# Input sums of the split products all on VectorE, chunks that open with their first product, and the last gating ahead of the sample group's value sums

## The edit

VectorE makes the T4 sum too, right behind the other three, and the low parts move into stage 0, behind the score minima. Tables and order on ScalarE follow (T4 before T1), and in stage 0 the product on T4 comes before that on T1. In every stage TensorE begins with the first block product; the value products of a pair go behind the first product of the next stage, then the scores. In the last stage two value sums move ahead into the stage, the last gating goes ahead of the remaining ones, and GpSimd multiplies by rstd before its sixth product with probabilities; in the last two stages it makes five of these products (three and two) instead of six.

```diff
@@ -56,6 +56,7 @@
 N_GEMM = N_TILES - (ATT1 - ATT0)
 HALF, SUB = TT // 2, TT // 4
 BLOCKS = 8
+FIRST_ORDER = (1, 2, 3, 4, 6, 5, 7, 8)
 
 PAR = {}
 _at = 0
@@ -280,10 +281,10 @@
 
             return t.rearrange("p (k n) -> p k n", k=2)
 
-        T3, T2, T1, T4 = range(4)
-        t_raw_x = [by_k(t) for t in (mixT[:, 0, :], t_sums[:, TT:2 * TT], zT[:, 9, :], zT[:, 10, :])]
-        t_high_x = [by_k(t) for t in (mixT_r[:, 1, :], t_sums_r[:, 0:TT], x_r[:, 0:TT], x_r[:, TT:2 * TT])]
-        t_low_x = [by_k(t) for t in (mixT_r[:, 0, :], t_sums_r[:, TT:2 * TT], z_r[:, TT:2 * TT], z_r[:, 2 * TT:3 * TT])]
+        T3, T2, T4, T1 = range(4)
+        t_raw_x = [by_k(t) for t in (mixT[:, 0, :], t_sums[:, TT:2 * TT], zT[:, 10, :], zT[:, 9, :])]
+        t_high_x = [by_k(t) for t in (mixT_r[:, 1, :], t_sums_r[:, 0:TT], x_r[:, TT:2 * TT], x_r[:, 0:TT])]
+        t_low_x = [by_k(t) for t in (mixT_r[:, 0, :], t_sums_r[:, TT:2 * TT], z_r[:, 2 * TT:3 * TT], z_r[:, TT:2 * TT])]
         x_11 = by_k(x_ring[:, 0, :])
 
         def quarters(t):
@@ -301,6 +302,10 @@
         def banks(s):
 
             return ((0, 2, 1), (1, 0, 2), (2, 1, 0))[s % 3]
+
+        def nth(s, b):
+
+            return BLOCKS * s + (FIRST_ORDER.index(b) + 1 if s == 0 else b)
 
         def gn(m):
 
@@ -666,8 +671,11 @@
             pe.wait_ge(kv_done, 3)
             pe.wait_ge(q_done, 2)
 
-            def values():
-
+            def values(p):
+
+                pe.wait_ge(pT_done, p * 4 + 4)
+                if p > 0:
+                    pe.wait_ge(c_done, p)
                 for t in range(2):
                     for mt in range(MT):
                         for hh in range(2):
@@ -726,64 +734,96 @@
                 def sums(t):
                     return t_high_x[t][:, :, sub], t_low_x[t][:, :, sub]
...
+                def first():
+                    pe.wait_ge(slow_done, 7 * p + 1)
+                    if s == 0:
+                        pe.wait_ge(z_used, 3 * ATT0 - 2)
+                    else:
+                        pe.wait_ge(ev_done, 4 * s - 2)
+                    block(bx, W1, xa, True).then_inc(pr_done, 1)
+                def second():
+                    pe.wait_ge(slow_done, 7 * p + 2)
+                    if s == 0:
+                        pe.wait_ge(z_used, 3 * ATT0 - 1)
+                        pe.wait_ge(xlo_done, KT - XG + 1)
+                    else:
+                        pe.wait_ge(ev_done, 4 * s)
+                    block(bz, W7, sums(T3), True).then_inc(pr_done, 1)
+                def third():
+                    pe.wait_ge(slow_done, 7 * p + 3)
+                    pe.wait_ge(seed_done, s + 1)
+                    if s == 0:
+                        pe.wait_ge(xlo_done, KT - XG + 2)
+                    block(by, W6, sums(T2), False).then_inc(pr_done, 1)
+                def fourth():
+                    pe.wait_ge(slow_done, 7 * p + 4)
+                    pe.wait_ge(seed_done, s + 1)
+                    block(bx, W2, xc, False)
+                    pe.wait_ge(plow_done, 2 * p + 1)
+                    plain(bx, 0, a).then_inc(pr_done, 1)
+                def fifth():
+                    pe.wait_ge(slow_done, 7 * p + 5)
+                    pe.wait_ge(kept_done, 3 * s + 2)
+                    if s == 0:
+                        pe.wait_ge(xlo_done, KT - XG + 4)
+                    block(by, W5, sums(T1), False).then_inc(pr_done, 1)
+                def sixth():
+                    pe.wait_ge(slow_done, 7 * p + 6)
+                    pe.wait_ge(kept_done, 3 * s + 1)
+                    if s == 0:
+                        pe.wait_ge(xlo_done, KT - XG + 3)
+                    block(bz, W4, sums(T4), False)
+                    pe.wait_ge(plow_done, 2 * p + 2)
+                    plain(bz, 1, a).then_inc(pr_done, 1)
+                def turn():
+                    for t in range(2):
+                        pe.wait_ge(pn_done, s * 4 + (2 + 2 * t))
+                        if s == 5 and t == 0:
+                            pe.wait_ge(sp_exp, 1)
+                        for n in range(4):
+                            last = pe.transpose(ps[:, 5 + t, n * P:(n + 1) * P],
+                                                probs[:, (4 * t + n) * P:(4 * t + n + 1) * P], ident[:, :])
+                        last.then_inc(pTp_done, 1)
+                def seventh():
+                    pe.wait_ge(slow_done, 7 * p + 7)
+                    if s == 0:
+                        turn()
+                    pe.wait_ge(kept_done, 3 * s + 3)
+                    block(bx, W3, xb, False)
+                    if s > 0:
+                        turn()
+                    plain(bx, 0, b).then_inc(pr_done, 1)
+                first()
+                if u == 0 and s > 0:
+                    values(p - 1)
+                scores(s)
                 if s == 0:
...
+                    second()
+                    third()
+                    fourth()
+                    sixth()
+                    fifth()
                 else:
...
+                    second()
+                    third()
+                    fourth()
+                    fifth()
+                    sixth()
+                seventh()
                 plain(by, 1, b).then_inc(pr_done, 1)
...
             for s in range(NCH):
                 stage(s)
+            values(NPAIR - 1)
             def gates(j, g):
@@ -1075,10 +1115,10 @@
                         act.wait_ge(pr_done, (2 * p - 1) * BLOCKS + {W1: 1, W7: 2, W6: 3, W2: 4, W5: 5, W4: 6, W3: 7}[n])
                     act.activation(s_high[n], s_from[n], ACT.Copy).then_inc(shigh_done, 1)
 
-            def plain_highs(p):
+            def plain_highs(p, tiles=(0, 1)):
 
                 act.wait_ge(w_in[1], 32 * (p + 2))
-                for v in range(2):
+                for v in tiles:
                     if p == 0:
                         act.wait_ge(z_done, 3 * ATT0)
                     else:
@@ -1088,10 +1128,7 @@
 
             def t_highs_x(t):
 
-                if t == T4:
-                    act.wait_ge(tscale_done, 9)
-                else:
-                    act.wait_ge(tsum_done, {T3: 1, T1: 2, T2: 3}[t])
+                act.wait_ge(tsum_done, {T3: 1, T1: 2, T2: 3, T4: 4}[t])
                 act.activation(t_high_x[t], t_raw_x[t], ACT.Copy).then_inc(xhi_done, 1)
 
             def scale_x(to, k0):
@@ -1121,9 +1158,10 @@
                     act.activation(sig_c[j], mixT[:, 6 + j, :], ACT.Sigmoid).then_inc(sig_done, 1)
 
             s_highs(0, (W5, W4, W3))
-            for t in (T3, T2, T1):
-                t_highs_x(t)
-            plain_highs(0)
+            t_highs_x(T3)
+            t_highs_x(T2)
+            plain_highs(0, (0,))
+            t_highs_x(T4)
 
             def attention(s):
 
@@ -1136,7 +1174,8 @@
                     act.wait_ge(ev_done, 4 * s - 1)
                 act.activation(ps[:, by, 0:SUB], ps[:, bx, 0:SUB], ACT.Copy).then_inc(seed_done, 1)
                 if s == 0:
-                    t_highs_x(T4)
+                    plain_highs(0, (1,))
+                    t_highs_x(T1)
                 for h in range(NH):
                     t, hh = h // 2, h % 2
                     n = hh * 2 + t
@@ -1513,9 +1552,6 @@
 
             early_blocks(0)
             s_lows(0, (W3,))
-            pool.wait_ge(tsum_done, 3)
-            pool.wait_ge(tscale_done, 8)
-            pool.tensor_tensor(t_raw_x[T4], t_raw_x[T4], t_raw_x[T2], ALU.subtract).then_inc(tscale_done, 1)
             plain_lows(0)
             pool.wait_ge(q_done, 2)
 
@@ -1541,15 +1577,16 @@
                     pool.wait_ge(rows_stored, 48)
                 else:
                     by_rstd(s - 1)
+                for n in (2 * s, 2 * s + 1) if s < 4 else ():
+                    times_queries(n)
+                for n in ((0, 1, 2), (3, 4))[s - 6] if s >= 6 else ():
+                    times_probs(n)
                 if s == NCH - 1:
                     low_w(12, 0)
-                for n in (2 * s, 2 * s + 1) if s < 4 else ():
-                    times_queries(n)
-                for n in (3 * s - 18, 3 * s - 17, 3 * s - 16) if s >= 6 else ():
-                    times_probs(n)
                 if u == 1 and p < 3:
                     early_blocks(p + 1)
             by_rstd(NCH - 1)
+            times_probs(5)
 
             def keep_xc(j):
 
@@ -1721,9 +1758,9 @@
             evac(3, 1, mixT[:, 7, grp(1)])
             dve.wait_ge(tsum_done, 2)
             dve.tensor_tensor(t_raw_x[T2], t_raw_x[T2], t_raw_x[T1], ALU.subtract).then_inc(tsum_done, 1)
-            t_low(T3)
-            dve.wait_ge(tscale_done, 9)
-            t_low(T2)
+            dve.wait_ge(tscale_done, 8)
+            dve.wait_ge(tsum_done, 3)
+            dve.tensor_tensor(t_raw_x[T4], t_raw_x[T4], t_raw_x[T2], ALU.subtract).then_inc(tsum_done, 1)
             evac(3, 2, mixT[:, 7, grp(2)])
 
             def key_sums(n):
@@ -1775,25 +1812,27 @@
                 if s == 5:
                     sample_max()
```

(26 more changed lines are left out.)

## The program it belongs to

```python
def mixer_layer(x, mk, mv, conv_buf, h0, g_pre, g_post, w_in, w_out, ...):
    h = rmsnorm(x, g_pre)
    z = h @ w_in                                  # 1032 rows, 1024 -> 2432 columns
    u, v, ga, xb, gb, q, gc = jnp.split(z, cuts, axis=-1)
    vn = rmsnorm(v by head, g_v)
    out_a = chunk_spatial_gate(u, vn, w_s, b_s) * jax.nn.silu(ga)
    xc, new_buf = causal_conv(xb, conv_buf, w_conv, b_conv)
    hs, h_last = rg_lru(xc, h0, ...)              # block matrices, sigmoids, scan
    out_b = hs * jax.nn.silu(gb)
    out_c = cross_attend(q, mk, mv) * jax.nn.silu(gc)   # 4 heads x 64, 256 memory tokens
    o = jnp.concatenate([out_a, out_b, out_c], axis=-1) @ w_out
    return x + rmsnorm(o, g_post), vn, new_buf, h_last

# mk, mv of the prompt group (1024 rows) come from mem_kv; the sample group (8 rows)
# attends to cached keys and values of its own
```

## Where the time went without the edit

| what | before |
|---|---|
| median of the timed runs | 382.75 us |
| the profiled execution's own time, and its span | 382.92 us, 381.2 us |
| busy: TensorE, VectorE, ScalarE, GpSimd | 96%, 77%, 58%, 43% |
| TensorE busy in 40 to 80 us, and granted clock | 35.98 of 40 us, 0.91 |
| TensorE busy in 180 to 200 us, and granted clock | 17.40 of 20 us, 0.91 |
| TensorE busy in each of the other windows from 80 to 340 us | all of it, clock 1.00 |
| VectorE busy in 220 to 240 us, 280 to 300 us | 19.84 and 19.13 of 20 us |
| waits of TensorE: first product on T2 for ScalarE's seed copy | 4.0 us |
| waits of TensorE: first transposes of v for VectorE's last gating | 2.6 us |
| two score minima; the T3 and T2 sums on VectorE | 1.27 us; 1.34 us each |

### Its profile

One profiled execution on the slowest core, in us unless ns is written; L12 is line 12 of the kernel. 1 busy time (PEld: TensorE's weight loads), 2 busy tenths in 40 slices (PEclk: granted clock), 3 DMA queues, 4 the chain that ended last, 5 costly groups with the idle time before them and its releaser, 6 DMA issues. The chain is left out here.

```text
span 381.2 us, 6184 instructions
## 1 busy us (share of the span) xinstructions
PE 367.3 (96%) x2406; PEld 343.0 (90%) x2406; DVE 292.2 (77%) x393; ACT 222.4 (58%) x403; POOL 162.9 (43%) x115
## 2 busy tenths in 40 slices
PE   8999999599999999999799999999999999999993
PEld 8999899599899899899699988999998889988883
DVE  4998897727478687465754999879469999869986
ACT  6977875567517517527576941883659417570523
POOL 1022799718928717925346223802271583000000
PEclk9999999699999999999989999999999999999999
DMA  7996143600410342515610101332304005030353
GB/s 283 400 408 245 56 146 78 220 2 20 146 58 0 113 117 59 167 56 158 184 40 18 57 0 58 124 153 111 112 0 167 2 13 185 26 113 0 110 197 140
DMA packets 21181, 43.28 MB, mean 114 GB/s; under 512 B 4600, under 2 KB 8992, under 8 KB 20896
## 3 DMA queue, kind: packets, MB, share of 16 engines
q1 hardware_dynamic: 21008, 42.81, 32.8%
q10 hardware_dynamic: 144, 0.08, 0.1%
HBM read 38.01 MB, written 4.87 MB: 112 GB/s over the span
## 5 line engine op out<-in xcount | busy, mean ns | idle before, releaser
L575 PE MATMUL ps<-x_hi,w_hi 128*128 128x344 f32 x258 | 83.4, 323 | 0.0
L575 PE MATMUL ps<-x_hi,w_lo 128*128 128x344 f32 x258 | 82.4, 319 | 0.0
L575 PE MATMUL ps<-x_lo,w_hi 128*128 128x344 f32 x258 | 82.4, 319 | 0.0
L1450 POOL TENSOR_TENSOR w_lo<-w_stage,w_hi 128x1024 fp32r<-128x1024 f32 x9 | 23.9, 2653 | 63.0 <-ACT w_hi L1008 48.6
L575 PEld LDWEIGHTS ps<-x_hi,w_hi 128*128 128x128 f32 x258 | 48.5, 188 | 0.6 <-issue 0.4
L575 PEld LDWEIGHTS ps<-x_lo,w_hi 128*128 128x128 f32 x258 | 48.5, 188 | 0.2
L575 PEld LDWEIGHTS ps<-x_hi,w_lo 128*128 128x128 f32 x258 | 48.5, 188 | 0.0
L695 PE MATMUL ps<-x_hi,w_hi 128*128 128x258 f32 x128 | 37.4, 292 | 0.0
L695 PE MATMUL ps<-x_hi,w_lo 128*128 128x258 f32 x128 | 36.8, 288 | 0.0
L695 PE MATMUL ps<-x_lo,w_hi 128*128 128x258 f32 x128 | 36.8, 287 | 0.0
L695 PEld LDWEIGHTS ps<-x_hi,w_hi 128*128 128x128 f32 x128 | 24.9, 194 | 0.0
(11 more groups left out here) (394 smaller groups left out, 1138.4 us busy)
## 6 DMA issues: line engine op xcount, KB each, us to landing
w_stage<-in_w_tiles SPq DMA_DIRECT2D x9, 512.0 KB, 3.5
mixT<-in_xT SPq DMA_DIRECT2D x8, 516.0 KB, 8.3
w_stage<-in_w_tiles SPq DMA_DIRECT2D x16, 256.0 KB, 3.6
x_ring<-in_x_all SPq DMA_DIRECT2D x6, 512.0 KB, 4.1
o_y<-zT SPq DMA_DIRECT2D x5, 512.0 KB, 2.8
zT<-in_w_mem SPq DMA_DIRECT2D x4, 512.0 KB, 11.8
cache<-in_kc SPq DMA_DIRECT2D x8, 256.0 KB, 3.1
cache<-in_vcT SPq DMA_DIRECT2D x8, 256.0 KB, 3.5
```

Of the source, the lines that this page charges most:

```text
L575: last = pe.matmul(ps[:, bank, 0:GN], w[:, slot, wk], xx[:, k, cols], start=(x == 0 and n == 0), stop=(x == KT - 1 and n == 2))
L1450: pool.tensor_tensor(w_lo[:, slot, :], w_stage[:, slot, :], w_hi[:, slot, :].bitcast(F), ALU.subtract).then_inc(wlo_done, 1)
```

## Timing with the edit

New time over old: 0.9848, so faster.

The changed kernel took 376.81 us (median, 376.29 to 377.56) where the kernel before took 382.79 us beside it: a ratio of 0.9848, 95% interval 0.9813 to 0.9884, so 6.0 us or 1.5% faster. The profiled execution took 377.56 us, with a span of 375.8 us (381.2 us before). TensorE's busy time hardly moved (367.3 to 365.9 us, the same 2406 matmuls); what went is mostly time in which it stood still, and some in which it ran slowly.

The account below looks back on a forecast made before the run. The prediction took TensorE, busy 96% of the span, to bound the kernel. Its terms summed as 382.75 - 4.2 - 0.6 = about 378.0 us, with a range of 376.0 to 380.8 us.

Parts of the forecast that it names:

- The handover: Where tile 12 begins: with the last gating ahead of the value sums, 2.6 + 1.6 = 4.2 us would come back.
- The first gap: In chunk 0, TensorE's 4.02 us wait for the seed copy: moving GpSimd's subtraction to VectorE would gain 0.6 us.
- The order of the chunks: In the chunk stages: starting each with its first product only reorders work where TensorE never waits, so no gain.
- The feared loss: From 220 to 240 us: VectorE cannot follow an earlier TensorE, most of 4.2 us returns as waits, about 382.8 us; within 1%: 0.28.

## Review

### Why the prediction was right

**The main cause.** TensorE did the same work and lost fewer microseconds waiting and running slowly at the handover from the last chunk to tile 12. Before, VectorE's queue held the last gating behind its sixth value sum (the forecast called it the fifth), that sum waited for GpSimd, and GpSimd waited 4.81 us for a DMA. TensorE needed only the gating. In the trace of the kernel before:

```profile
181.74 1.03 PE L675 MATMUL ps<-mixT,kv 128*64 128x256 f32 x8
182.70 0.42 PE L575 MATMUL ps<-x_hi,w_hi 128*128 128x344 f32 x1
...
188.01 0.69 DVE L1739 TENSOR_REDUCE vs<-cache 128x2 f32<-128x512 f32 x1 [2.71 <-POOL cache L1532]
188.61 0.68 DVE L1758 TENSOR_TENSOR mixT<-ps,mixT 128x512 f32<-128x512 f32 x1
189.24 1.07 ACT L1230 ACTIVATE zT<-zT 128x1032 f32<-128x1032 f32 x1 [4.05 <-POOL zT L1512]
```

With the end of the stages alone reordered, on VectorE and GpSimd, the kernel took 378.03 us where the kernel before took 382.56 us, and TensorE's 2.60 us wait disappeared from its profile.

**The handover was forecast at 4.2 us** (2.6 us idle and 1.6 us of slow clock behind it); the distance between the first two groups of tile 12 shrank by 4.41 us, from 10.47 to 6.06 us. Not every execution pays the slow part: with only the order of the chunks changed, no slow stretch followed a like wait of 2.71 us, the distance was 9.52 us (181.60 to 191.12), and by it the gap is worth an estimated 3.5 us. The forecast had the gating done near 183.5; it ran from 182.18 to 182.87. Its input had been ready at about the same point before, too: the value products ended at 182.77 and the gating began at 188.61. The Trainium skill (page "TensorE: Matmul & The Clock Gate", section "Architectural detail: the array is 16× 32×32, not 1× 128×128") states that VectorE and ScalarE take their instructions strictly first in, first out. The traces agree: a ready instruction of 0.68 us stood 5.8 us behind value sums, and one low part, that TensorE was not waiting for.

**GpSimd's order was needed too**, which the forecast did not say. It gave the whole 4.2 us to the gating's place on VectorE; that this sum came true is luck in so far as the change also moved GpSimd's last product with rstd. With the changed kernel's GpSimd order alone put back the median rose by 1.9 us to 378.74 us: the gating ran in time, but ScalarE's sigmoid then waited 2.71 us for GpSimd's last rstd product, and TensorE waited 1.1 us for the copies behind the sigmoid. One late DMA had held two chains (before, that sigmoid waited 4.05 us for GpSimd and began at 189.24, just ahead of the transposes that waited for the gating, at 189.35), and the change freed both. GpSimd's order without VectorE's was not run. Nor were the two value sums that moved into the last stage run by themselves; the trace gives them little weight at this gap: two such sums take 1.26 us, and the gating was done 3.1 us before the transposes that need its banks (182.87 and 185.95).

**The first gap**, TensorE's 4.02 us wait at the start of the eight chunk stages, **was forecast to give 0.6 us**; the eight stages became 1.09 us shorter in the profile, and with the sums moved alone the kernel took 381.67 us for 382.56 us, 0.9 us less, with an interval (0.9952 to 0.9997) that nearly reaches no difference. The chain is as forecast: the T4 sum went from 2.40 us on GpSimd to 1.58 us on VectorE, the seed copy came in time, and the low part of T3, now behind the score minima, became what TensorE waits for; it ended at 69.45 where about 69.0 was forecast. The size was read from the wrong place: the forecast compared when the T2 product starts (70.3 for 70.8). That product came at 71.03, later than before, because the T3 product had moved behind the gap. What counts is the idle time, 3.29 us for 4.02 us, so 0.73 us of the 1.09 us. The slow stretch behind it began and ended more than a microsecond earlier (69.6 to 75.5 for 70.8 to 76.8 us) but was about as long; where the other 0.36 us came from was not traced.

**The order of the chunks was forecast at nothing**, from stretches in which TensorE is busy in every microsecond. Alone, it took 381.90 us against 382.56 us, with an interval of 0.9953 to 1.0013, and both gaps stayed.

**The feared loss did not come.** The forecast's rival was that VectorE, 99% busy from 220 to 240 us, could not follow a TensorE that arrives earlier. VectorE is still busy for 19.50 of these 20 us, and TensorE is busy in all of the time from 80 to 340 us. The 5 us that TensorE was early at the start of tile 12's second group (188.12 for 193.17) are still there at the last operation (373.26 for 378.64).

**The sum.** The forecast was 378.0 us and the kernel took 376.81 us, within the stated range, with 1.2 us more gained than forecast. The parts measured alone, 4.5 us for the end of the stages, 0.9 us for the sums and 0.7 us that cannot be told from nothing for the order, make 6.1 us; the whole gave 6.0 us. Each part is known to no better than 1 to 1.5 us either way, so that they meet this closely is luck, and so the 1.2 us cannot be divided among the terms.

### What to carry to other kernels

When an engine waits, walk back through each queue and ask what the late instruction was waiting for and what it only stood behind; side work that depends on a DMA belongs behind everything that the busiest engine needs, on each engine that the DMA can stop. A late transfer may hold more than one chain, so moving one instruction may only uncover the next. And price a gap in the busiest engine by its idle time and the slow stretch behind it, not by when some later product starts.

### What the runs showed of the hardware

A gap on TensorE did not cost the same in every execution. In the profile before, the 2.60 us wait was followed by a stretch at half speed; with only the chunks' order changed, a 2.7 us wait at the same place was followed by none. The windows of the kernel before (us, length, busy time and count of TensorE, granted clock, DMA share, GB/s):

```profile
188.00:190.00 2.00, 0.65 (x4) 0.86 0.84 218
190.00:192.00 2.00, 2.00 (x9) 0.50 0.03 9
192.00:194.00 2.00, 2.00 (x12) 0.78 0.03 8
```

and those of the kernel with only the chunks' order changed:

```profile
188.00:190.00 2.00, 1.38 (x9) 1.00 0.36 89
190.00:192.00 2.00, 2.00 (x16) 1.00 0.04 8
```

A clock of 0.50 is the lower level, 1.2 GHz, and 1.00 the upper, 2.4 GHz: 9 matmuls in 2 us against 16, of a somewhat different mix; the same gate products start 0.29 us apart in the first and 0.16 us apart in the second. The first gap shows it too: behind the 4.02 us wait TensorE ran at 0.50 until 76.8 us, for 6.0 us; behind the 4.29 us wait with only the chunks' order changed it did so until 74.4 us, for 3.4 us. Two profiles of one program are not at hand, but its timed runs point the same way: of the kernel before, the five executions with a granted clock of 0.994 or 0.995 over the whole span took 380.44 to 381.70 us, and the two with 0.979 took 384.22 and 384.39 us. So a saving of a microsecond, like that of the sums, can't be read from one execution. The Trainium skill (page "TensorE: Matmul & The Clock Gate", section "What's actually happening") says of a kernel's start that the monitor behind the clock runs freely and that the point of transition differs from run to run. For gaps inside a kernel these traces agree, with 6.0 and 3.4 us of slow clock behind like waits.

An operation on VectorE with two SBUF inputs was slower beside GpSimd. The low part of T2 took 2.28 us before, with GpSimd working all through it, and 1.22 us in the changed kernel, where GpSimd had finished; with only the chunks' order changed, and GpSimd working again, it took 2.27 us. The Trainium skill (page "GPSIMD Engine Reference", section "1. Specifications") says that GpSimd shares its SBUF interfaces with VectorE, with contention for such operations; the two durations agree.
